# Shared-expert sums 2 to 7 on ScalarE and GpSimd instead of VectorE, in a fused token mixer and mixture-of-experts layer

## The chip, the cores and the metric

The kernel runs on one core of one Trainium2 chip, in one launch. The metric is the device time of one execution in microseconds (us), taken as the median of three runs. Five instruction streams work side by side on the core: TensorE (PE; its weight loads are listed as PEld), VectorE (DVE), ScalarE (ACT), GpSimd (POOL) and SyncE (SP), which here issues DMAs. They meet only at semaphores.

## The reference, cut to what matters

The layer is a token mixer (a state-space branch and a windowed attention branch), a LayerNorm that gives x1, and a mixture of experts over x1. The change touches the place where x1 and the shared expert start the accumulator into which the routed experts are then added:

```python
def moe_ffn(x, router_w, router_bias, w_gate, w_up, w_down, sh_gate, sh_up, sh_down):
    ...                                   # x2 = x1 as 1024 tokens x 1024
    routed, _ = lax.scan(expert_block, jnp.zeros_like(x2), ...)
    shared = swiglu(x2, sh_gate, sh_up, sh_down)
    return (routed + shared).reshape(B, L, D)

x = layer_norm(DEEPNORM_ALPHA * x + mix, ln1_g[l], ln1_b[l])              # x1
ffn = moe_ffn(x, ...)
x = layer_norm(DEEPNORM_ALPHA * x + ffn, ln2_g[l], ln2_b[l])
```

So the accumulator in DRAM begins as ALPHA * x1 + shared(x1), 1024 x 1024 in float32.

## The kernel before

Routing and the shared expert stand in `project_and_route`, the routed experts in `experts`. `project_and_route` returns one function for each engine, and `experts` calls these first in its own five streams, so that each engine runs straight on from routing into the loop over experts. The order on each engine is the order in which the code is written; there is no scheduler.

**The shared expert's last product.** The 1024 tokens are eight shares of 128. `down(s)` on PE multiplies the hidden rows of share `SHARES[s]` by the down weights: twelve matmuls of 128x512 into two banks of PSUM (`ps_s`, one pair of banks for even s, the other for odd s). `add_share(s)` on DVE then makes ALPHA * x1 + PSUM in one instruction of 128x1024 (L2560) and counts `acc_ready`. `down(s)` for s of 2 and more waits until the sum of s-2 has read its banks. x1 comes from `back`, four slots of 128x1024: shares 0 and 1 still lie in SBUF, 2 and 3 are loaded early, 4 to 7 are loaded back from DRAM (`load_back`) into the slot that the share four places before has left. The x1 rows lie in chunk order, so this input is read with a step of 128 elements (`by_chunk`). The sum goes to `acc`, four slots too; shares 4 to 7 write into slots 2, 3, 0 and 1 and must wait until the earlier share's store to DRAM (`acc_out`) has landed. SP stores each sum when it is counted, issues the load back, after the fourth store the down weights of expert item 0, and after the eighth all three weights of item 1 (`load_weights`).

**The items.** Expert work goes in items of up to 192 rows of one expert. Before an item can be gathered DVE must select its rows (`select`: 16 comparisons), PE sums the selection (`sums`), DVE turns the sums into row numbers (`indices`, counted by `idx_made`), and POOL gathers (`gather`: three indirect DMAs in this stage). Items 0, 1 and 2 are selected between the share sums on DVE: select 0, sums 0 and 1, indices 0, select 1, sums 2 and 3, indices 1, select 2, sums 4 to 7. On PE `sums` of item 0 stands after `down(1)` and that of item 1 after `down(3)`.

**The first item.** When the shares have left PSUM, PE turns the gathered rows (`turn_rows`), ACT copies them, and the item's first products (L2776, called gate and up below) begin. ACT splits the down weights into a high part in two pieces (`split_hi`, L2827) and DVE takes the low part of each piece, `split_lo`, one subtraction of two SBUF inputs a piece (L2895). After that DVE reads its loop bounds, keeps item 0's numbers, makes the indices of item 2, selects item 3 and only then makes item 0's hidden rows (L2920), without which PE can't start item 0's second product (L2792). On ACT, `split_hi` of item 1 stands ahead of the copies of item 1's rows and waits for the down weights of item 1.

POOL does nothing between the pieces of the gates and the first gather, and nothing between the second gather and that of item 2 but hold for the stores.

Of the kernel before, what the change touches and what calls it, by code (L numbers as in the profile page):

```python
# [19 lines left out]
ALU = mybir.AluOpType  # L20
ACT = mybir.ActivationFunctionType
# [6 lines left out]
NT = L // P  # L28
# [14 lines left out]
CAP = 192  # L43
# [8 lines left out]
ALPHA = 2.0 ** 0.25  # L52
# [1772 lines left out]
def by_row(t):  # L1825

    return t.rearrange("p (q k) -> p q k", k=KD)


def by_chunk(t):  # L1830

    return t.rearrange("p (k q) -> p q k", k=KD)
# [129 lines left out]
def project_and_route(nc, m, cst, io, merged, it, scr, out_first):  # L1962
# [5 lines left out]
    with ExitStack() as stack:  # L1968
# [67 lines left out]
                 "logits_done", "logits_copied", "r_done", "score", "mask", "pos_done", "cnt_done", "over", "place_done",  # L2036
# [4 lines left out]
         logits_done, logits_copied, r_done, score_ready, mask_ready, pos_done, cnt_done, over_ready, place_done,  # L2041
# [7 lines left out]
        it.shares = acc_ready  # L2049
# [9 lines left out]
        def routing_sync(sp):  # L2059
# [43 lines left out]
            for i in range(NT):  # L2103
                sp.wait_ge(acc_ready, i + 1)
                sp.dma_start(acc_d[:, SHARES[i], :], acc[acc_at(i)]).then_inc(acc_out[acc_at(i)], 16)
                if i < 4:
                    load_back(i + 4)
                if i == 3:
                    load_weights(sp, io, it, 0, 0, (2,))
# [4 lines left out]
        def routing_pool(pool):  # L2114
# [34 lines left out]
            for n in range(2):  # L2149
                it.gather(pool, n, n, CAP)  # L2150

        def routing_tensor(pe, read_end):
# [54 lines left out]
            def down(s):  # L2207
                if s >= 2:
                    pe.wait_ge(acc_ready, s - 1)
                tile = slice(P * SHARES[s], P * SHARES[s] + P)  # L2210
                for half in range(2):
                    for c in range(2):
                        ins = mm3(pe, ps_s[:, 2 * (s % 2) + half, :], h_hi[:, c, tile], h_lo[:, c, tile],
                                  d_hi[:, c, 512 * half:512 * half + 512], d_lo[:, c, 512 * half:512 * half + 512], c == 0, c == 1)
                    if half:
                        ins.then_inc(dn_done, 1)
                    if s >= 2 and len(ends) < len(WIDTHS):
                        ends.append(read_end(pe, len(ends)))
# [55 lines left out]
            for s in range(NT):  # L2274
                down(s)
                if s == 1 or s == 3:
                    it.sums(pe, ps_it, s // 2, CAP)
            return ends

        def routing_scalar(act):  # L2280
# [70 lines left out]
            for n in range(4):  # L2351
                act.wait_ge(gu_done, n + 1)
                if n:
                    act.wait_ge(h_made, n)
                act.activation(silu[:, :], ps_s[:, 2 * (n % 2), :], ACT.Silu).then_inc(silu_made, 1)
                if n == 0:
                    split_hi(2, d_hi, d_raw, ld_d)
                act.wait_ge(h_made, n + 1)
                act.activation(h_hi[:, n // 2, 512 * (n % 2):512 * (n % 2) + 512], h[:, :], ACT.Copy).then_inc(h_hi_made, 1)

        def routing_vector(dve):
# [190 lines left out]
            def add_share(s):  # L2552
                dve.wait_ge(dn_done, s + 1)
                if s < 2:
                    dve.wait_ge(turned, 2 * NT)
                else:
                    dve.wait_ge(ld_back[slot_at(s)], 16 * (s // 4 + (1 if slot_at(s) >= 2 else 0)))
                if s >= 4:
                    dve.wait_ge(acc_out[acc_at(s)], 16)
# [5 lines left out]
            dve.wait_ge(pieces_made, 1)  # L2565
            it.select(dve, chi, 0, CAP)
            add_share(0)
# [3 lines left out]
            add_share(2)  # L2571
            add_share(3)
            it.indices(dve, chi, ps_it, 1, 1)
            it.select(dve, chi, 2, CAP)
            for s in range(4, NT):
                add_share(s)
# [15 lines left out]
def experts(nc, m, cst, io, scr, it, ln2, merged, out, routing):  # L2592
# [6 lines left out]
    with ExitStack() as stack:  # L2599
# [59 lines left out]
        with nc.Block() as block:  # L2659
# [77 lines left out]
            def _(pe):  # L2737
# [69 lines left out]
                pe.wait_ge(it.shares, NT - 1)  # L2807
# [3 lines left out]
                pe.wait_ge(it.shares, NT)  # L2811
# [294 lines left out]
```

## Time and profile before

| | us |
|---|---|
| median of three runs (lowest, highest) | 2015.89 (2015.21, 2017.33) |
| the profiled execution, its own time | 2014.82 |
| its span, first to last instruction | 2013.1 |
| PE busy in the span | 1932.9 (96%) |
| DVE busy | 1113.8 (55%) |
| ACT busy | 761.6 (38%) |
| POOL busy | 545.8 (27%) |

Times in the rows are microseconds from the start of the span. The stage that the change touches runs from about 1134 us (the first `down`) to about 1189 us (the first product of item 1). A row of a timeline tells start, length, engine, source line, operation, and what is written from what; in brackets stands how long the engine was idle just ahead of it and what ended that. "issue" there is a wait for nothing that the profile shows. DMAs are issued by one engine and run by themselves, so their rows on SP and POOL are the issue alone.

### The profile page before, as it was taken

Reading aid. Unit: us, or ns where it says so; the run is one execution under the profiler, and the core shown is the slowest. Engines: PE = TensorE matmul, PEld = TensorE weight load, DVE = VectorE, ACT = ScalarE, POOL = GpSimd, SP = SyncE. Lnnn points to the kernel's source line nnn. Section 1 sums busy time; section 2 is a strip of 40 time slices with the busy share of each in tenths; the row PEclk is TensorE's granted clock in tenths of the full one; section 3 lists DMA queues with packets and bytes.
Section 4 is the critical chain, followed back from the end, with each engine's and each line's share of the span. In section 5 each row is a group of like instructions: output and inputs, shape, how many; then the busy total and the mean of one; then the engine's idle time right before and its main releaser. Section 6 shows DMA issues by size and latency. Waiting matters only on the chain.

```text
span 2013.1 us, 38535 instructions
## 1 busy us (share of the span) xinstructions
PE 1932.9 (96%) x12659; PEld 1676.2 (83%) x12659; DVE 1113.8 (55%) x3378; ACT 761.6 (38%) x1495; POOL 545.8 (27%) x894
## 2 busy tenths in 40 slices
PE   8999999999999999999999989999999999999991
PEld 8778889888988778888787779888988889998981
DVE  6735663565366553232657755555555556666654
ACT  3424551554244541111544033333334444333334
POOL 7365565000023300000100224433444442222210
PEclk9999999999999999999999999999999999999996
DMA  5521312212334421110331489999999999999995
GB/s 171 119 79 53 85 48 74 64 49 58 95 91 116 137 71 49 46 47 16 127 141 63 157 309 299 318 324 316 314 328 333 333 320 369 369 370 343 347 337 192
DMA packets 173654, 376.35 MB, mean 187 GB/s; under 512 B 24724, under 2 KB 115764, under 8 KB 148720
## 3 DMA queue, kind: packets, MB, share of 16 engines
q1 hardware_dynamic: 147568, 307.82, 42.4%
q0 software_dynamic: 25408, 67.16, 14.8%
q8 instruction: 58, 0.95, 0.2%
q14 instruction: 44, 0.36, 0.1%
q10 hardware_dynamic: 576, 0.05, 0.0%
HBM read 322.29 MB, written 63.14 MB: 191 GB/s over the span
## 4 chain that ended last, share of the span: by engine, by line
PE 37%; DMA 10%; DVE 2%; ACT 1%; issue 1%; DVEq 0%; POOLq 0%; POOL 0%; SPq 0%; ACTq 0%
PE ps_gu L2776 18%; DMA scr_acc<-y_main,out_idx 7%; PE ps_ye L92 2%; PE ps_wo L92 2%; PE ps_wo L93 2%; PE ps_wo L94 2%; PE ps_ye L94 2%; PE ps_ye L93 2%; PE ps_gu L2745 2%; DMA w_raw<-in_exp_w_up 2%; PE ps_ye L2792 2%; DMA x_main<-scr_x,idx 1%; PE ps_xt L2753 0%; PE ps_xt L1940 0%; ACT x_main L2997 0%
## 5 line engine op out<-in xcount | busy, mean ns | idle before, releaser
L2776 PE MATMUL ps_gu<-xe,w_raw 128*128 128x136 f32 (+7 forms) x4096 | 502.6, 283 | 2.0 <-DMA w_raw<-in_exp_w_up 2.0
L2776 PEld LDWEIGHTS ps_gu<-xe,w_raw 128*128 128x128 f32 x4096 | 490.9, 191 | 2.7 <-DMA w_raw<-in_exp_w_up 2.5
L2718 POOL DMA_INDIRECT scr_acc<-y_main,out_idx x64 | 99.5, 1555 | 277.3 <-DMA scr_acc<-y_main,out_idx 147.8
L1198 ACT ACTIVATE w_raw_first<-w_raw_first,o_stage 128x128 f32<-128x128 f32 (+1 forms) x192 | 86.3, 450 | 199.6 <-DVE o_stage L1144 198.8
L2895 DVE TENSOR_TENSOR w_lo<-w_raw,w_hi 128x1024 fp32r<-128x1024 f32 x128 | 150.4, 1216 | 2.2 <-ACT w_hi L2827 2.2
L2827 ACT ACTIVATE w_hi<-w_raw 128x1024 fp32r<-128x1024 f32 x128 | 127.9, 1048 | 28.4 <-DMA w_raw<-in_exp_w_down 28.3
L2865 ACT ACTIVATE y_main<-ps_ye,gate 128x512 f32<-128x512 f32 (+2 forms) x128 | 88.0, 688 | 115.8 <-PE ps_ye L94 115.8
L2712 POOL DMA_INDIRECT scr_acc<-y_rest,out_idx x38 | 66.8, 1757 | 216.1 <-ACT y_rest L2859 202.6
L2920 DVE TENSOR_TENSOR e_h<-e_silu,ps_gu 128x128 f32<-128x128 f32 (+7 forms) x128 | 37.2, 291 | 141.4 <-PE ps_gu L2776 138.4
L2847 ACT ACTIVATE e_silu<-ps_gu 128x128 f32<-128x128 f32 (+7 forms) x128 | 36.0, 282 | 206.7 <-PE ps_gu L2776 173.9
L92 PE MATMUL ps_ye<-w_hi,e_h_hi 128*128 128x512 f32 (+2 forms) x256 | 106.8, 417 | 0.3 <-DVE e_h_lo L2924 0.2
L1930 DVE TENSOR_SCALAR e_sel<-e_slots,e_place 128x256 bf16<-128x256 bf16 (+1 forms) x520 | 105.1, 282 | 0.0
L94 PE MATMUL ps_ye<-w_hi,e_h_lo 128*128 128x512 f32 (+2 forms) x256 | 100.3, 392 | 0.0
L93 PE MATMUL ps_ye<-w_lo,e_h_hi 128*128 128x512 f32 (+2 forms) x256 | 100.0, 390 | 0.0
L1356 POOL TENSOR_TENSOR o_stage<-o_stage,att_wts 128x512 f32<-128x512 f32 x8 | 8.8, 1097 | 296.0 <-DVE att_wts L1346 296.0
L1914 POOL DMA_INDIRECT x_main<-scr_x,idx x64 | 68.6, 1072 | 74.7 <-issue 49.1
L1095 PEld LDWEIGHTS ps_mixer<-merged,w_raw_first 128*128 128x128 f32 x560 | 78.3, 192 | 10.4 <-ACT w_raw_first L1207 1.8
L1095 PE MATMUL ps_mixer<-merged,w_raw_first 128*128 128x64 f32 x560 | 85.6, 261 | 1.1 <-DVE w_raw_first L1152 1.1
L1157 DVE COPY o_stage<-ps_mixer 128x64 f32<-128x64 f32 x192 | 42.5, 221 | 76.4 <-PE ps_mixer L1095 76.0
L92 PE MATMUL ps_mixer<-xT_hi,w_hi_first 128*128 128x512 f32 x192 | 79.1, 412 | 3.1 <-DVE merged L631 2.4
L92 PE MATMUL ps_mixer<-v_w_hi,xT_hi 128*128 128x512 f32 x192 | 79.8, 415 | 2.2 <-DVE merged L922 2.0
L913 DVE TENSOR_TENSOR v_w_lo<-v_w_raw,v_w_hi 128x512 fp32r<-128x512 f32 x48 | 33.4, 698 | 83.4 <-ACT v_w_hi L909 83.4
(518 smaller groups left out, 4680.1 us busy)
## 6 DMA issues: line engine op xcount, KB each, us to landing
w_raw<-in_exp_w_gate SPq DMA_DIRECT2D x64, 1024.0 KB
w_raw<-in_exp_w_up SPq DMA_DIRECT2D x64, 1024.0 KB
w_raw<-in_exp_w_down SPq DMA_DIRECT2D x64, 1024.0 KB
w_raw_first<-in_w_in SPq DMA_DIRECT2D x24, 512.0 KB
v_w_raw<-in_w_in SPq DMA_DIRECT2D x48, 256.0 KB
scr_att<-o_stage SPq DMA_DIRECT2D x16, 264.0 KB, 3.0
att_prev<-scr_att SPq DMA_DIRECT2D x16, 264.0 KB, 4.5
merged<-in_x_cols SPq DMA_DIRECT2D x8, 512.0 KB, 8.3
```

The source lines that it names most:

```text
L92: eng.matmul(out, lh, rh, start=first, stop=False, skip_group_check=True)
L93: eng.matmul(out, lh, rl, start=False, stop=False, skip_group_check=True)
L94: return eng.matmul(out, ll, rh, start=False, stop=last, skip_group_check=True)
L1095: ins = pe.matmul(ps_o[:, w % 2, 0:DH], probs_T[:, w % 2, P * j:P * j + P], v_cur[:, kb, P * hp + DH * h2:P * hp + DH * h2 + DH], start=(j ...
L1198: act.activation(probs[:, w % 2, 0:n], probs[:, w % 2, 0:n], ACT.Exp, scale=-1.0, bias=o_stage[:, blk, at + 1:at + 2], accum_out=o_stage[: ...
L1914: pool.indirect_dma_start(out=self.x_main[j][0:rows, :], out_offset=None, in_=self.x_rows[0], in_offset=bass.IndirectOffsetOnAxis(ap=self. ...
L1930: ins = dve.tensor_scalar(self.sel[:, s, 0:slots], self.slots[:, 0:slots], self.place[:, s:s + 1], None, ALU.is_equal)
L2718: pool.indirect_dma_start(out=acc_rows[0], out_offset=bass.IndirectOffsetOnAxis(ap=out_idx[j][0:rows, 0:1], axis=0), in_=y_main[j][0:rows, ...
L2776: ins = pe.matmul(ps_gu[:, 2 * w + c, 0:width], w3(raw[j][w])[:, k, P * c:P * c + P], xT[:, k, 0:width], start=(k == 0), stop=(k == KD - 1))
L2827: act.activation(piece_of(hi[j], piece), piece_of(raw[j][DOWN], piece), ACT.Copy).then_inc(hi_made, 1)
L2865: act.activation(y_main[j][0:rows, 512 * half:512 * half + 512], ps_y[0:rows, half, :], ACT.Copy, scale=gate[j][0:rows, 0:1]).then_inc(y_e ...
L2895: tt(piece_of(lo[j], piece), piece_of(raw[j][DOWN], piece), piece_of(hi[j], piece).bitcast(F32), ALU.subtract).then_inc(lo_made, 1)
```

## The change

Sums 0 and 1 stay on DVE as they were. For shares 2 to 7 the one DVE instruction becomes three: ACT multiplies the loaded x1 by ALPHA in place (`scale`), ACT copies the PSUM banks to `acc`, and POOL adds the scaled x1 to `acc` in place, reading x1 with the same step of 128 elements. Three new semaphores count these: `share_scaled`, `share_copied` and `share_summed`. PE's wait for free banks is now for the copy (from share 2 on), and so is its wait ahead of the first item. SP's stores wait for POOL's add. Only the copy now waits for the earlier store out of the same `acc` slot.

On DVE sum 0 moves ahead of the first selection. On PE the `sums` of items 0 and 1 move behind `down(2)` and `down(4)`. On POOL the adds of shares 2 and 3 stand between the gathers of items 0 and 1, and those of 4 to 7 behind the second gather.

```diff
@@ project_and_route
-        it.shares = acc_ready
+        BY_DVE = 2
+        it.share_copied, it.copied_shares = share_copied, NT - BY_DVE
+        released = lambda s: (acc_ready, s + 1) if s < BY_DVE else (share_copied, s + 1 - BY_DVE)
+        summed_at = lambda s: (acc_ready, s + 1) if s < BY_DVE else (share_summed, s + 1 - BY_DVE)
+        acc_free = lambda s: [(acc_out[acc_at(s)], 16)] if s >= 4 else []
+        back_loaded = lambda s: (ld_back[slot_at(s)], 16 * (s // 4 + (1 if slot_at(s) >= 2 else 0)))
@@ routing_sync
-                sp.wait_ge(acc_ready, i + 1)
+                sp.wait_ge(*summed_at(i))
@@ routing_pool
-            for n in range(2):
-                it.gather(pool, n, n, CAP)
+            def add_share(s):
+                pool.wait_ge(share_copied, s + 1 - BY_DVE)
+                rows = by_row(acc[acc_at(s)])
+                pool.wait_ge(share_scaled, s + 1 - BY_DVE)
+                pool.tensor_tensor(rows, by_chunk(back[slot_at(s)]), rows, ALU.add).then_inc(share_summed, 1)
+            it.gather(pool, 0, 0, CAP)
+            for s in range(BY_DVE, 4):
+                add_share(s)
+            it.gather(pool, 1, 1, CAP)
+            for s in range(4, NT):
+                add_share(s)
@@ routing_tensor
             def down(s):
                 if s >= 2:
-                    pe.wait_ge(acc_ready, s - 1)
+                    pe.wait_ge(*released(s - 2))
...
-                if s == 1 or s == 3:
-                    it.sums(pe, ps_it, s // 2, CAP)
+                if s == 2 or s == 4:
+                    it.sums(pe, ps_it, s // 3, CAP)
@@ routing_scalar, behind the last piece of the hidden rows
+            def scale(s):
+                act.wait_ge(*back_loaded(s))
+                act.activation(back[slot_at(s)], back[slot_at(s)], ACT.Copy, scale=ALPHA).then_inc(share_scaled, 1)
+            for s in (BY_DVE, BY_DVE + 1):
+                scale(s)
+            for s in range(BY_DVE, NT):
+                act.wait_ge(dn_done, s + 1)
+                for sem, value in acc_free(s):
+                    act.wait_ge(sem, value)
+                act.activation(acc[acc_at(s)], ps_s[:, 2 * (s % 2):2 * (s % 2) + 2, :].rearrange("p h n -> p (h n)"),
+                               ACT.Copy).then_inc(share_copied, 1)
+                if s + 2 < NT:
+                    scale(s + 2)
@@ routing_vector
+            add_share(0)
             it.select(dve, chi, 0, CAP)
-            add_share(0)
             add_share(1)
             it.indices(dve, chi, ps_it, 0, 0)
             it.select(dve, chi, 1, CAP)
-            add_share(2)
-            add_share(3)
             it.indices(dve, chi, ps_it, 1, 1)
             it.select(dve, chi, 2, CAP)
-            for s in range(4, NT):
-                add_share(s)
@@ experts, the first item on PE
-                pe.wait_ge(it.shares, NT - 1)
+                pe.wait_ge(it.share_copied, it.copied_shares - 1)
...
-                pe.wait_ge(it.shares, NT)
+                pe.wait_ge(it.share_copied, it.copied_shares)
```

POOL, from the first gather on: `x_main`, `x_rest` and `x_rest_more` are the rows gathered for an item, and `wo_raw` and `merged` hold the slots of `acc`, `sh_raw` and `merged` those of `back`.

```order
 L1914 DMA x_main<-scr_x,idx 128x1024
 L1918 DMA x_rest<-scr_x,idx 128x256
 L1918 DMA x_rest_more<-scr_x,idx 128x256
+L2159 TENSOR_TENSOR wo_raw<-sh_raw,wo_raw 128x1024 x2
 L1914 DMA x_main<-scr_x,idx 128x1024
 L1918 DMA x_rest<-scr_x,idx 128x256
 L1918 DMA x_rest_more<-scr_x,idx 128x256
```

Two adds now stand ahead of the second gather; four more follow it, ahead of everything that POOL does for the items.

DVE, around the indices of item 0 (L1953 is their first instruction, L1930 and L1932 the end of a selection):

```order
 L1930 TENSOR_SCALAR e_sel<-e_slots,e_place 128x256
 L1932 TENSOR_SCALAR e_sel_more<-e_slots_more,e_place 128x128
-L2560 SCALAR_TENSOR_TENSOR merged<-merged,ps_wo 128x1024 x2
+L2585 SCALAR_TENSOR_TENSOR merged<-merged,ps_wo 128x1024
 L1953 TENSOR_TENSOR e_idx_f<-ps_wo,e_neg_slot 128x3
```

One sum stands there instead of two, the other having moved ahead of the selection; ahead of the indices of item 1 and behind the last selection none is left.

ACT, behind the shared expert's last hidden rows, where before the copies of the first item's rows came next:

```order
+L2378 ACTIVATE sh_raw<-sh_raw 128x1024 x2
+L2386 ACTIVATE wo_raw<-ps_wo 128x1024
+L2378 ACTIVATE merged<-merged 128x1024
+L2386 ACTIVATE wo_raw<-ps_wo 128x1024
+L2378 ACTIVATE merged<-merged 128x1024
+L2386 ACTIVATE wo_raw<-ps_wo 128x1024
+L2378 ACTIVATE sh_raw<-sh_raw 128x1024
+L2386 ACTIVATE wo_raw<-ps_wo 128x1024
+L2378 ACTIVATE sh_raw<-sh_raw 128x1024
+L2386 ACTIVATE merged<-ps_wo 128x1024 x2
```

Twelve instructions are new; the scaling of share s+2 always stands behind the copy of share s.

## Rows read from the trace of the kernel before

**Rows 1.** Stretches: length, busy (count) of PE, PEld, DVE, ACT, POOL; PEclk, DMA share, GB/s

```profile
1134.00:1170.00 36.00, 28.66 (x186) 22.57 (x184) 27.43 (x80) 2.77 (x6) 6.31 (x6) 0.95 0.82 304
1170.00:1200.00 30.00, 28.35 (x218) 26.66 (x216) 16.95 (x70) 9.63 (x17) 10.92 (x9) 1.00 0.91 302
```

**Rows 2.** Timeline of PE: first `down`, `down(6)`, rows of item 0, gate and up, second product, item 1

```profile
1134.45 0.50 PE L92 MATMUL ps_wo<-wo_hi 128*128 128x512 f32 x1
...
1160.01 0.50 PE L92 MATMUL ps_wo<-wo_hi 128*128 128x512 f32 x1 [1.62 <-DVE wo_raw L2560]
...
1165.63 1.03 PE L2745 MATMUL ps_gu<-ident,x_main 128*128 128x128 f32 x8
...
1169.92 10.65 PE L2776 MATMUL ps_gu<-xe,w_raw 128*128 128x192 f32 x64
...
1183.31 1.93 PE L2792 MATMUL ps_ye<-w_raw,e_h 128*32 128x256 f32 x32 [1.65 <-issue]
...
1188.80 10.65 PE L2776 MATMUL ps_gu<-xe,w_raw 128*128 128x192 f32 x64
```

**Rows 3.** Timeline of DVE, the same stretch

```profile
1139.90 3.80 DVE L2560 SCALAR_TENSOR_TENSOR merged<-merged,ps_wo 128x1024 f32<-128x1024 f32 x2
...
1144.41 0.16 DVE L1959 TENSOR_TENSOR idx<-e_idx_f 128x3 int32<-128x3 f32 x1
...
1149.08 3.76 DVE L2560 SCALAR_TENSOR_TENSOR wo_raw<-sh_raw,ps_wo 128x1024 f32<-128x1024 f32 x2
...
1169.95 2.36 DVE L2895 TENSOR_TENSOR w_lo<-w_raw,w_hi 128x1024 fp32r<-128x1024 f32 x2 [2.18 <-ACT w_hi L2827]
1176.21 0.17 DVE L2913 COPY out_idx<-idx 128x3 int32<-128x3 int32 x1 [3.90 <-issue]
...
1182.86 0.35 DVE L2920 TENSOR_TENSOR e_h<-e_silu,ps_gu 128x192 f32<-128x192 f32 x1
```

**Rows 4.** Timeline of POOL: first and last DMA of the first gather

```profile
1145.59 1.32 POOL L1914 DMA_INDIRECT x_main<-scr_x,idx  x1 [29.79 <-issue]
...
1148.53 0.99 POOL L1918 DMA_INDIRECT x_rest_more<-scr_x,idx  x1 [0.30 <-issue]
```

**Rows 5.** POOL's two-input instructions by line: ns min/median/max, first and last start, shapes

```profile
L1357 POOL TENSOR_TENSOR att_prev<-att_prev,att_wts x8: 1906/1916/2247, 569.3 to 685.2; 128x1024 f32<-128x1024 f32 x8
L1358 POOL TENSOR_TENSOR att_prev<-att_prev,o_stage x8: 1276/1292/1622, 571.3 to 687.1; 128x512 f32<-128x512 f32 x8
L1808 POOL TENSOR_TENSOR scan_prod<-scan_fac,states x127: 348/356/1250, 96.1 to 344.3; 128x64 f32<-128x64 f32 x127
L1809 POOL TENSOR_TENSOR states<-states,scan_prod x127: 266/272/1041, 96.6 to 344.8; 128x32 f32 x127
```

**Rows 6.** POOL and DVE side by side at 1108 us; L2447 over its four runs

```profile
1108.88 1.19 POOL L2144 TENSOR_TENSOR ln_shift<-merged 128x512 f32<-128x512 f32 x1
...
1108.97 1.65 DVE L2447 TENSOR_TENSOR wo_lo<-ln_junk,wo_hi 128x512 fp32r<-128x512 f32 x1 [0.70 <-ACT wo_hi L2359]
...
1111.63 3.06 POOL L2144 TENSOR_TENSOR ln_shift<-ln_shift,merged 128x512 f32<-128x512 f32 x1
...
L2447 DVE TENSOR_TENSOR wo_lo<-ln_junk,wo_hi x4: 692/1027/1652, 1109.0 to 1133.7; 128x512 fp32r<-128x512 f32 x4
```

**Rows 7.** SP's last two stores and w_down of item 1; landing of scr_acc, then scr_x

```profile
1165.14 2.98 SPq L2105 DMA_DIRECT2D scr_acc<-merged  x2
...
1169.82 0.38 SPq L2589 DMA_DIRECT2D w_raw<-in_exp_w_down  x1
...
DMA to landing us min/median/max: 2.6/3.9/5.7
...
DMA to landing us min/median/max: 4.1/6.3/6.6
```

**Rows 8.** ACT: `split_hi` of item 1, and a group: busy, mean ns | idle before

```profile
1178.92 2.01 ACT L2827 ACTIVATE w_hi<-w_raw 128x1024 fp32r<-128x1024 f32 x2 [3.19 <-DMA w_raw<-in_exp_w_down]
...
L2871 ACT ACTIVATE xe<-ps_gu 128x512 f32<-128x512 f32 x2 | 1.1, 594 | 33.0 <-PE ps_gu L2745 33.0
```

More of the change, by code:

```diff
@@ L2035, in project_and_route @@
                  "ld_rows", "turned", "x_hi", "x_lo", "ld_r", "ld_b", "ld_d", "r_hi", "r_lo", "sh_hi", "sh_lo",
-                 "logits_done", "logits_copied", "r_done", "score", "mask", "pos_done", "cnt_done", "over", "place_done",
+                 "logits_done", "logits_copied", "r_done", "score", "mask", "share_copied", "share_scaled", "share_summed", "pos_done", "cnt_done", "over", "place_done",
                  "place_ready", "tab_done", "tab_ready", "gates", "pieces", "gu_done", "silu", "h", "h_hi", "h_lo", "dn_done", "acc",
@@ L2040, in project_and_route @@
          ld_rows, turned, x_hi_made, x_lo_made, ld_r, ld_b, ld_d, r_hi_made, r_lo_made, sh_hi_made, sh_lo_made,
-         logits_done, logits_copied, r_done, score_ready, mask_ready, pos_done, cnt_done, over_ready, place_done,
+         logits_done, logits_copied, r_done, score_ready, mask_ready, share_copied, share_scaled, share_summed, pos_done, cnt_done, over_ready, place_done,
          place_ready, tab_done, tab_ready, gates_ready, pieces_made, gu_done, silu_made, h_made, h_hi_made, h_lo_made, dn_done, acc_ready,
@@ L2553, in add_share @@
                 dve.wait_ge(dn_done, s + 1)
[L2554 to L2559, printed above, removed]
+                dve.wait_ge(turned, 2 * NT)
                 dve.scalar_tensor_tensor(out=by_row(acc[acc_at(s)]), in0=by_chunk(back[slot_at(s)]), scalar=ALPHA,
```

## The prediction

> **What bounds the kernel now.** I read the busy time by stretches first. From 1134 to 1170 us, the stage of the change, PE is busy 28.66 of 36 us; from 1170 to 1200 us, the first items, 28.35 of 30 [rows 1], and over the whole span 96%. So PE paces the loop over items, and what shifts PE at items 0 and 1 shifts the end by as much: the loads of later items wait for PE to free their buffers, so no work that began earlier can absorb a shift. The question is only when PE passes that point.
>
> PE's timeline gives the marks: first `down` at 1134.45, `down(6)` at 1160.01 behind a wait of 1.62 us for a sum on DVE, rows of item 0 at 1165.63, gate and up at 1169.92, item 0's second product at 1183.31 behind a wait of 1.65 us, and item 1's gate and up at 1188.80 [rows 2]. The profile calls that last wait "issue", but DVE's second hidden half ran from 1182.86 to 1183.21 [rows 3], just ahead of it: PE waits there for DVE. DVE's way to this point is a chain without slack: `split_lo` ends at 1172.31, loop bounds and loop setup take until 1176.21, then come the indices, a selection and the hidden rows [rows 3]. PE starts the second product 11.0 us after the end of `split_lo`. A second mark is `split_hi` of item 1 on ACT, which waited 3.19 us for the down weights of item 1 and started when they landed, at 1178.92 [rows 8].
>
> **What a GpSimd add costs.** No row shows this add (128x1024, two SBUF inputs, one with a step of 128 elements). From below: 1.92 us for 128x1024 where one input is a broadcast (L1357). With two full inputs in runs, 1.29 us for 512 elements (L1358). The scan's two lines read an operand with a long step, 0.356 us for 64 elements and 0.272 for 32 [rows 5]: 2.62 ns an element and 0.19 us fixed, so 2.88 us for 1024. With the same fixed part L1358 gives 2.15 ns an element, 2.39 us for 1024 in runs. From above: on DVE the strided sum costs 1.90 us (half of 3.80) against 1.18 (half of 2.36) for two inputs in a row [rows 3], a ratio of 1.61; 2.39 x 1.61 = 3.85. I take 2.88, since its rows are GpSimd's own with a long step, and keep 1.92 to 3.85.
>
> Here a page speaks against that price. The Trainium skill, "GPSIMD Engine Reference", section "Performance pitfalls for Q7 kernels", says that a read step over 8 bytes costs about 2.9 instead of 1.9 cycles an element, half as much again. Laid on the 2.39 us that would be an estimated 3.5 us an add; the rows of the scan, whose step is as long, show a smaller toll, and the case in which the page is right is a rival below.
>
> **Part 1, up to the first item's products.** Sum 0 goes first: PE's `down` lasts 2.81 us (1160.01 to 1165.63 holds two), so the first product is there at 1137.3 and the sum ends at about 1139.3. A selection takes 4.5 us (1144.57 to 1149.08), so select 0 ends at 1143.8, sum 1 at 1145.7, and the indices (0.87 us from 1143.70 to 1144.57) at 1146.6, 2.0 us later than now [rows 2, 3]. The gather ends 4.95 us after the indices (1144.57 to 1149.52) [rows 3, 4], so at 1151.6. Add 2 then runs to 1154.5 and add 3 to 1157.4.
>
> PE meanwhile runs `down(2)` to `down(5)` with small waits, since these wait for copies on ACT: 512 elements out of PSUM take 0.594 us, 1024 between that and twice it; as a 1024-element piece out of SBUF takes 1.0 (two in 2.01) I take 1.0, for the scaling too [rows 8]. Then the path closes through DRAM: copy 4 writes the `acc` slot of share 2, so it waits for add 2 and the landing of its store, 3.9 us (2.6 to 5.7) [rows 7]. Store 2 lands at 1158.4, copy 4 ends at 1159.4, `down(6)` at 1162.2. Load 6 lands at about 1160, between 4.1 and 6.6 us after its issue [rows 7], its scaling ends at 1161; store 3 lands at 1161.3, copy 5 ends at 1162.3, `down(7)` at 1165.1, copy 7 at 1166.2. Before, the rows were turned at 1165.63. So item 0's gate and up begin at about 1169.5, 0.4 us earlier. With landings at the ends of their ranges it is 1.5 us either way. All of the 7 us of idle PE in this stage could be had only if POOL and DRAM were not in this path.
>
> **Part 2, what POOL's adds do to DVE.** The second gather starts behind add 3 and behind indices 1, some of which read two SBUF inputs and come between the adds: 1157.8, plus 4.95 gives 1162.7. Adds 4 to 7 would end at 1165.6, 1168.5, 1171.4 and 1174.3. `split_lo` becomes ready at about 1169.9. POOL and DVE clash when both read SBUF with two inputs: L2447 takes 0.69 us alone and 1.65 beside the POOL add that began 0.09 us ahead of it; and the POOL add queued behind a long DVE subtraction takes 3.06 instead of 1.19 us [rows 6]. One waits for the whole of the other, and the one that waited goes next. So the first piece waits for add 6 and runs from 1171.4 to 1172.6, add 7 to 1175.5, the second piece to 1176.7. That is 4.4 us later than 1172.31. Nothing hides it: the chain to the hidden rows had no slack, and PE's own gain of 0.4 us is swallowed, since PE then waits longer at the second product. If the phase falls otherwise (add 6 ending just ahead of 1169.9, or add 5 just behind it) it is 2.4 to 2.9 us.
>
> **Part 3, what is queued behind the last add.** SP's last store now waits for add 7, and the weights of item 1 are issued behind that store. Before, the last store was issued at 1167.8 (0.3 us ahead of 1168.12), w_down at 1169.82, and it landed at 1178.92: 11.1 us in all [rows 7, 8]. From 1175.5 that gives 1186.6. On ACT, `split_hi` (2.0) and then five copies of 512 elements or fewer stand ahead of item 1's products, at 0.594 each at most 3.0 [rows 8]: 1191.6, against 1188.8 + 4.4 = 1193.2 by part 2. So it is covered, by 1.6 us; with a dearer add the cover is gone.
>
> What else moves costs nothing: POOL's next gather (item 2) is needed only at the end of item 1's products, and item 2's weights have their own slack of some 10 us.
>
> **The sum.** -0.4 on PE's own path, +4.4 through DVE, +2.8 through the weights; the latest decides: **+4.4 us**. The profiled execution took 2014.82 us, 1.07 below the median of the three runs; set on the median of 2015.89 this is **2020.3 us**. Its own range, from the phase and from 2.6 to 3.2 us an add, is +2.4 to +6.5. About 0.2% (4.0 us) is what a measurement of this kernel tells from no change, so the forecast lies at that edge.
>
> **The rivals.**
> *No clash, not slower.* If add 7 ends ahead of 1169.9, `split_lo` is free and DVE, with no sums 4 to 7 to make, goes as early as ACT allows. From 1151.6 to 1169.9 there is room for the indices and the second gather (5.4 us) and six adds of 2.15 us: that is the turning point. For it speaks L1357 (1.92), against it that L1357 has only one full input and no long step [rows 5]. Adds of 1.92 also bring Part 1 forward by about 1 us: -1.5 us, 2014.4. The most there is to win is these 1.5 and what is left of the 1.65 us wait, so even this hardly passes 4.0.
> *Steps cost nothing.* Adds of 2.39 us: the last ends at about 1171.4, only it clashes, the second piece ends at 1173.7: +1.4 us, 2017.3. For it: POOL's tile in runs; against: the scan's slope.
> *The dear add.* At 3.5 to 3.85 us, adds 2 and 3 end at 1158.6 to 1159.3, add 7, with one or both pieces between, at 1180.3 to 1182.4; the weights of item 1 land at 1191.4 to 1193.5 and ACT's queue lets PE into item 1 at 1196.4 to 1198.5: +7.6 to +9.7, 2023.5 to 2025.6. For it: DVE's toll for the step; against: the scan. The page's rule named above falls here, at the lower end.
> *TensorE's clock.* In the stage with PE's waits the granted clock averages 0.95, in the next 1.00 [rows 1]; the new wait of some 4 us ahead of `down(6)` may lower it further. It would delay Part 1 by 1 to 2 us, which Part 2 covers; it is in the range, not a case.
>
> **How the numbers follow.** Forecast 0.50, of which 0.28 over +4.0; steps free 0.20; dear add 0.18; no clash 0.12, of which 0.04 beyond -4.0 by something that I don't see. Faster 0.04, same 0.22 + 0.20 + 0.08 = 0.50, slower 0.28 + 0.18 = 0.46. The range leaves out the upper half of the dear add and the lower half of no clash: 2014.3 to 2024.5.
>
> **What would show it.** In the new trace: POOL's adds near 2.9 us; the first gather about 2 us later; a wait of some 4 us on PE ahead of `down(6)`, ended by ACT; gate and up of item 0 within 1.5 us of 1169.9; L2895 stretched to two or three times 1.18 us beside a POOL add; PE's wait ahead of item 0's second product grown from 1.65 to about 6 us; w_down of item 1 issued about 8 us later. The forecast is wrong if the adds take under 2.15 us or don't block `split_lo`, or if the loop absorbs a shift.

## The result, and the profile after

The changed kernel takes 2019.37 us (median; 2015.26 to 2026.89) against 2015.16 us (2011.70 to 2019.76) for the kernel before on the same chip: a ratio of 1.0018, 95% interval 1.0011 to 1.0026, or some 3.6 us more (the medians differ by 4.2). The forecast was 4.4 us more. The sum came out right, but its largest term for a reason other than the one given.

Executions start this stage at slightly different times, so the marks below are counted from the last small step ahead of it, the cast of `item_e` on DVE (at 1134.56 in the profile before, 1133.97 in the one after). The two profiled executions took 2014.82 and 2017.22 us, 2.4 apart, so the marks tell where time goes, and the ratio how much.

| us from that cast | before | after |
|---|---|---|
| rows of item 0 turned on PE | 31.07 | 31.40 |
| gate and up of item 0 begin | 35.36 | 39.06 |
| second product of item 0 begins | 48.75 | 52.47 |
| gate and up of item 1 begin | 54.24 | 57.97 |

Up to the turned rows 0.3 us is lost; 3.4 us more are lost between these and gate and up, and the 3.7 stay. The timeline of PE in the changed kernel (columns as in [rows 2], which are the same marks before):

```profile
1157.05 0.79 PE L92 MATMUL ps_wo<-wo_hi 128*128 128x512 f32 x1 [3.64 <-ACT wo_raw L2386]
...
1162.34 0.63 PE L92 MATMUL ps_wo<-wo_hi 128*128 128x512 f32 x1
...
1172.37 0.38 PE L1940 MATMUL ps_xt<-e_info,e_sel 128*128 128x6 bf16 x8 [4.03 <-DVE e_sel_more L1932]
1173.03 12.39 PE L2797 MATMUL ps_gu<-xe,w_raw 128*128 128x192 f32 x64
...
1186.44 1.93 PE L2813 MATMUL ps_ye<-w_raw,e_h 128*32 128x256 f32 x32
```

The new wait is the 4.03 us ahead of L1940, the `sums` of item 2, which stand ahead of item 0's gate and up. It was ended by a selection on DVE. DVE's own timeline shows the selection's last comparison stretched, and POOL's what ran beside it:

```profile
1150.96 4.85 DVE L1956 TENSOR_TENSOR e_idx_f<-e_idx_f,e_dummy 128x3 f32<-128x3 f32 x1
...
1160.13 12.11 DVE L1932 TENSOR_SCALAR e_sel_more<-e_slots_more,e_place 128x128 bf16<-128x128 bf16 x1
1172.16 2.35 DVE L2916 TENSOR_TENSOR w_lo<-w_raw,w_hi 128x1024 fp32r<-128x1024 f32 x2
...
1176.89 0.17 DVE L2934 COPY out_idx<-idx 128x3 int32<-128x3 int32 x1 [2.38 <-issue]
```

```profile
1150.03 5.75 POOL L2159 TENSOR_TENSOR wo_raw<-sh_raw,wo_raw 128x1024 f32<-128x1024 f32 x2
1157.12 1.00 POOL L1914 DMA_INDIRECT x_main<-scr_x,idx  x1 [1.34 <-DVE idx L1959]
...
1159.74 1.01 POOL L1918 DMA_INDIRECT x_rest_more<-scr_x,idx  x1 [0.30 <-issue]
1160.76 5.80 POOL L2159 TENSOR_TENSOR wo_raw<-merged,wo_raw 128x1024 f32<-128x1024 f32 x2
1166.51 5.67 POOL L2159 TENSOR_TENSOR merged<-sh_raw,merged 128x1024 f32<-128x1024 f32 x2
```

A 128x3 addition of 0.16 us took 4.85, until adds 2 and 3 were both done. The last of item 2's sixteen comparisons, 0.24 us as a rule, took 12.11: it ended when all four adds had ended. No semaphore stands between the two, so the streams do not meet at semaphores alone. The comparison began 0.63 us ahead of add 4, beside the last DMA instruction of the second gather, and at its usual length would have been done ahead of the add; what held it for these first tenths is not shown. So the loss hangs on tenths of a microsecond: it is in the profiles of e3 and e5 below too, but not in that of e4, which has the same code up to add 4. In how many of the 20 executions it struck is not known. `split_lo` came behind and was held by nothing.

The second loss is in the clock (columns as in [rows 1]):

```profile
1155.00:1163.00 8.00, 5.95 (x14) 4.68 (x15) 7.18 (x22) 4.24 (x5) 6.03 (x5) 0.57 0.93 293
...
1169.00:1175.00 6.00, 2.63 (x30) 2.64 (x31) 5.51 (x3) 1.65 (x2) 3.17 (x2) 0.56 0.57 202
1175.00:1180.00 5.00, 5.00 (x27) 5.00 (x27) 1.64 (x13) 0.33 (x1) 0.00 (x0) 0.84 0.97 395
```

The first row is the stretch of `down(6)`. Around and behind the wait for the comparison (the other two rows) the granted clock averages 0.56 and then 0.84, where it was 1.00 before [rows 1]; gate and up last 12.39 us instead of 10.65. So 3.70 (start) + 1.74 (length) - 1.65 (the old wait ahead of the second product, now gone) = 3.8, against 3.7 measured.

### The profile page after: what moved, and what is told of

Its sections match the earlier page's. It is cut to its first block, busy times and chain, and to the rows that moved or that the text cites. A ratio compares the mean times of both kernels' runs of the same rounds, so it can differ in the third digit from the quotient of the medians.

```text
span 2015.4 us, 38551 instructions
## 1 busy us (share of the span) xinstructions
PE 1933.6 (96%) x12659; PEld 1677.2 (83%) x12659; DVE 1122.0 (56%) x3372; ACT 774.5 (38%) x1507; POOL 562.6 (28%) x900
## 4 chain that ended last, share of the span: by engine, by line
PE 44%; DMA 4%; DVE 2%; ACT 1%; issue 0%; DVEq 0%; SPq 0%; POOLq 0%; ACTq 0%
PE ps_gu L2797 23%; PE ps_ye L92 3%; DMA w_raw<-in_exp_w_up 3%; PE ps_ye L94 3%; PE ps_ye L93 3%; PE ps_gu L2766 2%; PE ps_wo L92 2%; PE ps_wo L94 2%; PE ps_wo L93 2%; PE ps_ye L2813 2%; DVE e_sel_more L1932 1%; PE ps_xt L1940 1%; ACT x_main L3018 0%; PE ps_xt L2774 0%; ACT x_main L3010 0%; PE ps_xt L1943 0%
## 5 line engine op out<-in xcount | busy, mean ns | idle before, releaser
L1930 DVE TENSOR_SCALAR e_sel<-e_slots,e_place 128x256 bf16<-128x256 bf16 (+1 forms) x520 | 105.0, 279 | 0.1
```

The costliest lines, as they stand in the source:

```text
L1930: ins = dve.tensor_scalar(self.sel[:, s, 0:slots], self.slots[:, 0:slots], self.place[:, s:s + 1], None, ALU.is_equal)
```

## The experiments

Theory A: the loss is POOL's adds, which hold DVE. Against it: the way of a share through DRAM (B), item 1's weights, issued 5.0 us later on the common count (C), the new order alone (D). E and F, formed on the way, concern DVE's entry into the loop. The table gives each kernel's ratio to the kernel before, and from its one profiled execution the four marks of the table above (a single profile differs from its kernel's median by up to 3.2 us, and by 5.0 in e10, whose cast came 4.5 us later than that of the kernel before).

| kernel | ratio, 95% interval | turned | gate and up 0 | second | gate and up 1 |
|---|---|---|---|---|---|
| e1_hold | 1.0009 (1.0000 to 1.0018) | 30.32 | 34.65 | 49.04 | 56.37 |
| e2_order | 1.0029 (1.0018 to 1.0040) | 37.48 | 41.78 | 55.19 | 60.69 |
| e3_room | 1.0020 (1.0011 to 1.0029) | 32.39 | 39.10 | 52.75 | 58.25 |
| e4_gap | 1.0016 (1.0007 to 1.0025) | 29.65 | 33.98 | 47.97 | 59.85 |
| e5_early | 1.0022 (1.0011 to 1.0034) | 30.27 | 39.14 | 53.48 | 58.98 |
| e6_hold_early | 1.0019 (1.0009 to 1.0029) | 30.90 | 35.25 | 51.47 | 59.68 |
| e7_four | 1.0005 (0.9995 to 1.0014) | 27.29 | 33.41 | 48.90 | 54.43 |
| e8_vector_adds | 1.0009 (1.0000 to 1.0018) | 24.73 | 29.06 | 48.52 | 55.27 |
| e9_vector_only | 0.9985 (0.9973 to 0.9996) | 27.84 | 32.17 | 46.16 | 51.70 |
| e10_before_bounds | 1.0001 (0.9992 to 1.0010) | 31.03 | 35.37 | 50.02 | 55.52 |
| e11_vector_bounds | 0.9996 (0.9979 to 1.0013) | 24.72 | 29.08 | 44.92 | 51.72 |
| e12_copies_only | 0.9981 (0.9972 to 0.9990) | 27.69 | 32.02 | 46.11 | 51.63 |

**e1_hold**, POOL waits for the selection that it had overtaken:

```diff
+            pool.wait_ge(it.sel_ready, 3)
             for s in range(4, NT):
                 add_share(s)
```

> The changed kernel with one wait more: GpSimd waits for item 2's selection (16 comparisons on VectorE) before its add 4. Theory A, the loss is item 2's last comparison, which is held from 1160.13 to 1172.24 us by GpSimd's four adds of 2.9 us back to back, and TensorE's wait of 4.03 us for it ahead of item 0's gate and up products: the comparison takes 0.24 us again and ends at about 1160.4, the adds start some 0.3 us later, gate and up start at about 1169.6 instead of 1173.0 and last 10.7 us instead of 12.4, because TensorE no longer idles ahead of them. split_lo is still held until about 1172.5 and the second product waits a little for what comes after it, so 2 to 3 us come back: 2016.4 to 2017.4, ratio to the kernel before 1.0000 to 1.0010. Theory B, the way of a share through DRAM (copy 4 waits for store 2, TensorE waits 3.64 us at down(6)): nothing changes, 2019.4, ratio 1.0018. Theory C, item 1's weights are issued 4.4 us later on the SyncE queue: nothing changes either, or 0.3 us more.

Gate and up begin 4.4 us earlier than in the changed kernel, ahead even of the kernel before; 1.1 of the 4.4 were there at the turned rows, and 3.3 are the comparison, which took 0.24 us here. That shows what it cost. But only half of the time comes back, and the intervals of the two ratios overlap: item 1's products are still 2.1 us late. The rows are below, with those of e4.

**e2_order**, the order of the change with all eight sums on DVE (`BY_DVE = NT`, nothing on ACT or POOL):

> The order of the changed kernel alone: the first sum ahead of the selection and the item sums a share later, with all eight sums on VectorE as in the kernel before, nothing on ScalarE or GpSimd. Theory A (the loss is GpSimd's adds): 2015 to 2016.3, ratio 0.9995 to 1.0005. Theory D (the new order delays gather 0 and the chain behind it): ratio 1.0010 to 1.0020, as the whole change.

Theory A missed here, and D asked too little: the order alone costs 5.8 us by the ratio. `sums` of item 1 now stand behind `down(4)`, which waits for sum 2 on DVE and then runs at the low clock (0.50 granted from 1151 to 1157 us); and DVE, with indices 1 next in its order, idles for these sums where it had none to wait for before. The row of PE, then that of DVE:

```profile
1151.55 0.80 PE L92 MATMUL ps_wo<-wo_hi 128*128 128x512 f32 x1 [4.02 <-DVE wo_raw L2584]
```

```profile
1157.72 0.16 DVE L1953 TENSOR_TENSOR e_idx_f<-ps_wo,e_neg_slot 128x3 f32<-128x3 f32 x1 [4.37 <-PE ps_wo L1943]
```

So in this order the sums out of PSUM on DVE cost time, and ACT's copies are worth far more than the prediction saw (e12). Whether the copies would do better or worse in the old order no run shows.

**e3_room**, two buffers that are free by then as `acc` slots of shares 4 and 5, so that copies 4 and 5 wait for no store:

```diff
+        acc = acc + [junk[:, :], gain[:, :]]
-        acc_at = lambda i: (0, 1, 2, 3, 2, 3, 0, 1)[i]
+        acc_at = lambda i: (0, 1, 2, 3, 4, 5, 0, 1)[i]
-        acc_free = lambda s: [(acc_out[acc_at(s)], 16)] if s >= 4 else []
+        acc_free = lambda s: [(acc_out[out_at(s)], 16)] if s >= 6 else []
```

(`out_at` keeps the old numbers for the stores' semaphores.)

> The changed kernel with two SBUF buffers more for shares 4 and 5, so that copies 4 and 5 wait for no store. Theory B (way through DRAM): TensorE's wait of 3.64 us at down(6) goes, the rows of item 0 are turned 3.5 us earlier, and so is everything behind them: 2016, ratio 1.0000. Theory A: the wait at down(6) goes and the rows are turned by about 1162, but item 2's last comparison is still held by GpSimd's adds 4 to 7, which start after gather 1 at 1160.8 as before, so TensorE waits 7 to 8 us instead of 4.0 ahead of the sums of item 2, which still stand at about 1172.4: 2019 to 2020, ratio 1.0016 to 1.0022.

B falls as the decider: nothing is won. The wait did not go, it moved on by one share. On ACT copy 5 stood behind the scaling of share 6, whose x1 was still on its way from DRAM:

```profile
1161.41 1.06 ACT L2379 ACTIVATE sh_raw<-sh_raw 128x1024 f32<-128x1024 f32 x1 [7.17 <-DMA sh_raw<-scr_x]
```

**e4_gap**, a gap between adds 4 to 7:

```diff
             for s in range(4, NT):
+                if s > 4:
+                    pool.wait_ge(share_summed, s - BY_DVE)
                 add_share(s)
```

> The changed kernel with GpSimd's adds 4 to 7 not back to back: ahead of adds 5, 6 and 7 GpSimd waits until its own add before has signalled its end. Theory A1 (the comparison that waits gets the port as soon as no add is queued right behind the one that ends): the comparison is held for one add instead of four, to about 1163.9, split_lo behind it is held for one add too, TensorE's wait ahead of item 0's gate and up goes as with a wait for the selection, 2 to 3 us come back: ratio 1.0000 to 1.0010. Theory A2 (GpSimd keeps the port for as long as it has adds to do, with a short gap too): the comparison lasts 12 us or more again, ratio 1.0018 to 1.0022.

The ratio lies between the two theories' ranges and decides nothing. The comparison happened to end just ahead of add 4 here, so it says nothing of the gap, but `split_lo` does. Its first piece met add 6 in e1, without a gap (DVE, then POOL):

```profile
1169.03 4.70 DVE L2917 TENSOR_TENSOR w_lo<-w_raw,w_hi 128x1024 fp32r<-128x1024 f32 x1 [8.24 <-ACT w_hi L2849]
...
1169.80 2.84 POOL L2159 TENSOR_TENSOR merged<-sh_raw,merged 128x1024 f32<-128x1024 f32 x1
```

and in e4, with one:

```profile
1168.32 2.97 DVE L2918 TENSOR_TENSOR w_lo<-w_raw,w_hi 128x1024 fp32r<-128x1024 f32 x1 [7.58 <-ACT w_hi L2850]
1175.28 0.17 DVE L2936 COPY out_idx<-idx 128x3 int32<-128x3 int32 x1 [0.20 <-issue]
...
1170.28 3.72 POOL L2159 TENSOR_TENSOR merged<-sh_raw,merged 128x1024 f32<-128x1024 f32 x1
```

Without a gap add 7 went straight on, in 2.84 us, and the piece that had waited since 1169.03 came only after it and ended at 1173.73. With a gap the piece got in behind add 6 and was done at 1171.29, and add 7 waited for it (3.72 us). A1 holds in this one instance with a gap; e6 and e7, without one, are as e1: both pieces together took 5.42 and 7.08 us there, and ended 2.2 us behind add 7. The time did not come back, for item 1's weights were now late. PE's next long wait was for rows of item 1 that ACT copies behind the split of those weights, 1.75 us in e1 and 4.08 us in e4:

```profile
1187.07 0.44 PE L2775 MATMUL ps_xt<-ident,x_rest_more 128*128 128x128 f32 x2 [1.75 <-ACT xe L2858]
```

```profile
1188.29 0.69 PE L2776 MATMUL ps_xt<-ident,x_rest_more 128*128 128x128 f32 x2 [4.08 <-ACT xe L2859]
```

ACT had waited for the landing of item 1's down weights until 1184.26 and 1185.48.

**e5_early and e6_hold_early**, item 1's weights ahead of the last four stores, without and with e1's wait:

```diff
                 if i == 3:
                     load_weights(sp, io, it, 0, 0, (2,))
-            load_weights(sp, io, it, 1, 1, (0, 1, 2))
+                    load_weights(sp, io, it, 1, 1, (0, 1, 2))
```

> The changed kernel with one move on SyncE's queue: item 1's three weight loads are issued right behind item 0's down weights, ahead of the stores of shares 4 to 7, instead of behind them. Theory A (item 2's held comparison decides while it is there, and item 1's weights stay covered): they land some 12 us earlier, by about 1171, and nothing else moves: 2019 to 2020, ratio 1.0016 to 1.0020. Theory C (the later weights are the loss): 2015.5 to 2016.5, ratio 1.0000 to 1.0005.

> GpSimd's wait for item 2's selection ahead of add 4, and item 1's weights issued ahead of the stores of shares 4 to 7. With the wait alone the stage up to item 1's products was 2.1 us longer than before, 1.75 us of it TensorE's wait for rows of item 1 that ScalarE copied behind the split of the late weights. If that is the second loss: the wait of 1.75 us goes and 0.2 to 0.6 us are left, 2015.5 to 2016.5, ratio 1.0000 to 1.0004. If loads issued earlier only share the DMA queues with the stores and with item 0's down weights, or another wait stands next: ratio 1.0008 to 1.0012, as with the wait alone.

C falls as the sole cause: alone the move wins nothing. With the hold it removed the wait for ACT and put a worse one in its place, and the ratio lies above both ranges expected. Between `split_lo` and the next instruction DVE was idle for 3.78 us (the row is e6's) where e1 had 1.51, the second product waited 4.29 us, and PE ran at the low clock behind that (0.50 granted from 1186 to 1190 us).

```profile
1178.71 0.17 DVE L2935 COPY out_idx<-idx 128x3 int32<-128x3 int32 x1 [3.78 <-issue]
```

**e7_four**, e6 with e3's buffers and with ACT's copies 4 and 5 ahead of its scaling of share 6:

> As the last (the wait, the early weights), and two buffers more for shares 4 and 5, with ScalarE's copies 4 and 5 ahead of its scaling for share 6, so that neither waits for a store or a load. If the way through DRAM is the next loss: TensorE's wait of 3.6 us at down(6) goes, rows of item 0 are turned 3 to 4 us earlier. Item 0's gate and up then start 3 us earlier; split_lo is held by the adds until about 1172.5 on the clock of the changed kernel, and the loop's bounds and setup on VectorE run beside that, so that the second product comes 1.5 to 3 us earlier: ratio 0.9985 to 0.9995. If the way through DRAM hides behind GpSimd's adds: ratio 0.9998 to 1.0004.

Rows turned 3.8 us earlier than in the kernel before, gate and up 2 us earlier, and yet the second product as before, 48.90: the weaker outcome, or a little worse. Once more DVE's step behind `split_lo` set the time (41.9 us from the cast, before 41.65).

**e8_vector_adds**, e7 without POOL: the adds on DVE, which also does the scaling in the same instruction (the diffs of e9, e12, e3 and e5 together, but with sums 2 and 3 behind indices 1):

> ScalarE copies sums 2 to 7 out of PSUM as in the changed kernel, but scales nothing; VectorE scales and adds from SBUF in one instruction, GpSimd adds nothing; sums 2 and 3 behind item 1's indices, 4 to 7 behind item 2's selection; the two buffers more and the early weights as in the last. If GpSimd's adds are the loss and the copies are worth having: TensorE waits for no sum behind down(2), rows of item 0 are turned by about 1161, split_lo ends at about 1169, the second product comes 3 to 5 us earlier: ratio 0.9975 to 0.9988. If what bounds the stage is VectorE's own work (30 us of sums, selections and indices in a row): split_lo ends as late as in the kernel before, ratio 0.9995 to 1.0005.

Gate and up begin 6.3 us earlier than before, the second product 0.2. `split_lo` ended at 1170.64, 1.65 us earlier than before on the common count, and then:

```profile
1176.13 0.17 DVE L2938 COPY out_idx<-idx 128x3 int32<-128x3 int32 x1 [5.50 <-issue]
...
1183.06 3.19 PE L2817 MATMUL ps_ye<-w_raw,e_h 128*32 128x256 f32 x32 [3.75 <-issue]
```

Early rows on PE are worth little while DVE is late, and behind the 3.75 us of idling the second product ran at a low clock (0.67 granted from 1183 to 1187 us; 3.19 us for what takes 1.93).

**e9_vector_only**, the change with one part undone, the adds on DVE instead of POOL:

```diff
@@ routing_pool
-            for s in range(BY_DVE, 4):
-                add_share(s)
             it.gather(pool, 1, 1, CAP)
-            for s in range(4, NT):
-                add_share(s)
@@ routing_vector
+            def add_copied(s):
+                dve.wait_ge(share_copied, s + 1 - BY_DVE)
+                rows = by_row(acc[acc_at(s)])
+                dve.wait_ge(share_scaled, s + 1 - BY_DVE)
+                dve.tensor_tensor(rows, by_chunk(back[slot_at(s)]), rows, ALU.add).then_inc(share_summed, 1)
             it.select(dve, chi, 1, CAP)
+            for s in (2, 3):
+                add_copied(s)
             it.indices(dve, chi, ps_it, 1, 1)
             it.select(dve, chi, 2, CAP)
+            for s in range(4, NT):
+                add_copied(s)
```

> The changed kernel with one part undone: the six adds stand on VectorE (plain adds from SBUF, 2 and 3 behind item 1's selection, 4 to 7 behind item 2's), GpSimd makes none; copies, scaling, order, buffers and the place of item 1's weights stay as changed. Theory A (the loss is GpSimd's adds, which hold VectorE and end late): an add takes 1.2 to 2.0 us, nothing is held, gate and up of item 0 start at about 1169.5 on the clock of the changed kernel, the weights of item 1 are issued 3 us earlier than there: ratio 0.9995 to 1.0006. Theory B (way through DRAM, which this kernel keeps): ratio 1.0013 to 1.0020.

Better than theory A asked: faster than the kernel before, by 0.15%, and 6.3 us shorter in this stage than with POOL's adds. That settles that POOL's adds are the loss: everything else of the change stayed. It does not part what they cost by holding DVE from what they cost by ending late, for the rows of item 0 are turned 3.6 us earlier too. DVE's adds and PE's waits:

```profile
1149.94 3.96 DVE L2595 TENSOR_TENSOR wo_raw<-sh_raw,wo_raw 128x1024 f32<-128x1024 f32 x2
...
1158.98 3.94 DVE L2595 TENSOR_TENSOR wo_raw<-merged,wo_raw 128x1024 f32<-128x1024 f32 x2
```

```profile
1156.08 0.50 PE L92 MATMUL ps_wo<-wo_hi 128*128 128x512 f32 x1 [0.56 <-ACT wo_raw L2382]
...
1166.69 10.65 PE L2803 MATMUL ps_gu<-xe,w_raw 128*128 128x192 f32 x64
...
1180.68 1.93 PE L2819 MATMUL ps_ye<-w_raw,e_h 128*32 128x256 f32 x32 [2.25 <-issue]
```

An add takes 1.97 us, no less than the old sum out of PSUM (1.90), so DVE does no less work. What is won is that PE waits for a copy of 1.02 us on a free engine and not for DVE to come round to the sum. The wait at `down(6)` fell from 3.64 to 0.56 us although copy 4 still waits for a store: share 2 is added in 1.98 us behind select 1 instead of in 2.9 us behind a gather.

**e10_before_bounds**, on the kernel before, tests the step that puzzled in e4 to e8:

```diff
+                kinds, rest_pairs, pairs = classes(dve)
                 split_lo(0, 0)
-                kinds, rest_pairs, pairs = classes(dve)
```

> The kernel before with one move on VectorE's queue: the loop bounds of the items are read ahead of item 0's split_lo instead of behind it. In the kernel before 3.90 us lie between split_lo's end and the next instruction. Theory E (they are the reading of the bounds, in series): 2 to 3.9 us of them go, VectorE has its indices and selection done earlier, TensorE's wait of 1.65 us ahead of the second product goes, and the rest hides behind TensorE's own work: ratio 0.9990 to 0.9994. Theory F (they are the entry into the loop, whose instructions have to be loaded): they stay or move with it, ratio 0.9997 to 1.0003.

```profile
1176.31 2.36 DVE L2895 TENSOR_TENSOR w_lo<-w_raw,w_hi 128x1024 fp32r<-128x1024 f32 x2 [4.10 <-issue]
1178.59 0.16 DVE L2913 COPY out_idx<-idx 128x3 int32<-128x3 int32 x1
```

By the trace E holds: the idle time moved with the reading of the bounds, 4.10 us ahead of `split_lo` and none behind it, and DVE was through 2.1 us earlier. The run is no faster all the same; its ratio lies in F's range. In this profile PE's granted clock was 0.50 from 1174 to 1180 us and gate and up lasted 13.63 us, behind idle time much like that of the kernel before (there 1.00 and 10.65). This execution was the slowest of its eleven, and whether the others do that was not tried.

```profile
1174.00:1180.00 6.00, 6.00 (x39) 6.00 (x36) 3.30 (x10) 1.39 (x3) 0.00 (x0) 0.50 0.99 357
```

**e11_vector_bounds**, e8 with e10's move and item 0's down weights loaded behind share 1's store:

> The kernel with scaled adds on VectorE, the two buffers more and the early weights, and two moves more: the loop bounds are read ahead of item 0's split_lo, and item 0's down weights are loaded behind share 1's store instead of share 3's (ScalarE waited 4.53 us for them). There, gate and up of item 0 started 6.3 us earlier than in the kernel before, but VectorE went on after split_lo only 5.50 us later, and the second product came no earlier. Theory E (reading the bounds): split_lo ends 2 to 4 us earlier, VectorE goes on right behind it, the second product comes 4 to 7 us earlier: ratio 0.9970 to 0.9982. Theory F (entry into the loop): only split_lo's own gain, at most 3 us: ratio 0.9988 to 1.0004.

By the ratio in F's range, with an interval wide enough to reach E's. By the trace part of each: DVE goes on right behind `split_lo`, as E has it, but `split_lo` itself ended 2.0 us later than in e8, not earlier. The second product came 3.8 us earlier than before, of which 2.5 are left at item 1, since it ran at a low clock again (0.63 granted from 1180 to 1184 us; 3.24 us behind a wait of 3.96).

**e12_copies_only**, e9 with the scaling undone too:

```diff
@@ routing_scalar
-            for s in (BY_DVE, BY_DVE + 1):
-                scale(s)
...
-                if s + 2 < NT:
-                    scale(s + 2)
@@ routing_vector, add_copied
-                dve.wait_ge(share_scaled, s + 1 - BY_DVE)
-                dve.tensor_tensor(rows, by_chunk(back[slot_at(s)]), rows, ALU.add).then_inc(share_summed, 1)
+                dve.wait_ge(*back_loaded(s))
+                dve.scalar_tensor_tensor(out=rows, in0=by_chunk(back[slot_at(s)]), scalar=ALPHA, in1=rows,
+                                         op0=ALU.mult, op1=ALU.add).then_inc(share_summed, 1)
```

> The kernel with the six adds on VectorE, and one part more of the change undone: ScalarE scales nothing, VectorE scales and adds in one instruction that reads x1 and ScalarE's copy from SBUF. What is left of the change is the order and ScalarE's six copies out of PSUM. An instruction of this kind took 1.92 to 2.03 us in the kernel with scaled adds, a plain add 1.98, so VectorE's work is the same; ScalarE has 6 us less to do and its copies stand behind no scaling that waits for a load, which can bring copies 4 to 6 up to 1 us forward. If the copies are what the stage gains by: ratio 0.9978 to 0.9992. If the scaling on ScalarE counts for something on VectorE: 0.9992 to 1.0005.

As expected, and the lowest ratio of all, if not clear of e9's: 2011.55 us against 2015.51. The scaled add costs the same (3.91 us for two), so ACT's scaling bought nothing.

```profile
1156.47 3.91 DVE L2591 SCALAR_TENSOR_TENSOR wo_raw<-merged,wo_raw 128x1024 f32<-128x1024 f32 x2
```

## Why the prediction was right, and where not

**The price of an add** was right: 2.84 to 2.93 us against 2.88, so the scan's long step was the row to go by. The estimate of 3.5 us from the Trainium skill, "GPSIMD Engine Reference", section "Performance pitfalls for Q7 kernels", was not seen here.

**Part 1** had the path right (PE's wait ahead of `down(6)` was 3.64 us for "some 4") and its sum partly by luck: rows of item 0 were turned 0.3 us later against a forecast of 0.4 earlier, because two errors cancel. Copy 4 ended 1.8 us earlier than forecast (the first gather came 1.1 us later than before, not 2.0), and `down(6)` took 5.29 us instead of 2.81, at a granted clock of 0.57 from 1155 to 1163 us.

**Part 2** had the mechanism and missed its victim. The prediction laid POOL's adds beside `split_lo` alone. It left select 2 out, 4.5 us of DVE work by its own figure, that must lie between indices 1 and `split_lo`, and so did not see that indices 1, held through adds 2 and 3, push it against add 4. Two sentences failed. "The one that waited goes next", read from two POOL instructions with a gap between them [rows 6], does not hold for adds back to back (e1 against e4). And "POOL and DVE clash when both read SBUF with two inputs" is too narrow: the comparison reads one SBUF tensor and a column of scalars. Of the signs listed, the stretched L2895 and the wait of about 6 us ahead of the second product did not come (2.35 us for the two pieces, and no wait). On the comparison the Trainium skill, "SBUF — State Buffer", section "Who interferes with whom", is wider than the rows I went by: VectorE in a two-port mode contends with GpSimd too, and the loser blocks for the whole instruction. The trace agrees that it blocks, but for four instructions, 12.11 us; that the comparison ran in such a mode no run shows.

**"A chain without slack"**, from `split_lo` to the hidden rows, is the step that would have been wrong even with the right victim. In e4 `split_lo` ended 3.0 us later than before on the common count (1175.08 less 1134.31 is 40.77; 1172.31 less 1134.56 is 37.75), and the instruction behind it came 0.7 us *earlier* (40.97 against 41.65). The 3.90 us of "issue" [rows 3] are DVE reading loop bounds (e10), and that goes on beside an instruction that is held: in e4 0.20 us of it is left. The Trainium skill, "Perfetto Trace Analysis", section "Sequencer Loop", has the sequencer push engine instructions into a queue and start control instructions itself; e4 agrees. Counted from the end of `split_hi`, DVE went on after 6.04 us in e4, and after 5.97 and 6.02 in e9 and e12, where nothing held `split_lo`. So a clash of `split_lo` costs next to nothing (e1: held 3.5 us, second product 0.3 us later than before), and the +4.4 came from this chain only by coincidence of size with the true 3.7.

**Part 3** forecast weights issued 8 us later and covered by 1.6 us. They came 5.0 us later on the common count and were covered, since gate and up were late as well. With the first loss removed they decide (1.75 us in e1, 4.08 in e4): a cover that depends on another loss is none.

**The clock** was put in the range as covered. It was a term: 1.74 us on gate and up, besides the 2.5 us on `down(6)` that Part 1's other error hid. That the wait ahead of gate and up brought the 1.74 is likely but not shown: these products took 10.65 us in e1, without that wait, but 12.33 in e4 and 13.63 in e10, without it too.

**The rival "no clash"** held 1.5 us, and what is left of the 1.65 us wait, to be the most there is to win with POOL's adds in the path. Part 1 says in passing that more could be had without POOL there, and goes no further; e12, without POOL, wins 3.8 us by its ratio, because copies on ACT uncouple PE from DVE's order (e2 is 9 us slower at item 1 with the same order).

## What to carry to other kernels

Freeing PSUM with a copy on an idle engine can pay even if the busy engine's work stays the same, because the producer no longer waits for that engine's order. Before two-input work goes to GpSimd, lay out every VectorE instruction beside it, the small ones too. A gap between GpSimd's instructions can end such a hold after one of them, though in e4 that alone won no time. Idle time marked "issue" may be sequencer work that runs beside a stalled instruction, so it does not add to a delay ahead of it.

## What was not expected of the hardware

- A VectorE instruction held beside GpSimd adds was not let in between adds that follow each other at once: 0.24 us became 12.11 through four adds and 0.16 became 4.85 through two; with a semaphore wait between the adds it got in after one (2.97 us for a piece of 1.18).
- On VectorE a sum with one input at a step of 128 elements costs 1.9 to 2.0 us for 128x1024 whether the other input is in PSUM or SBUF, scaled or not; two inputs in runs cost 1.18.
- DVE's step into the item loop took 5.3 us from the last piece of `split_hi` in the kernel before and in e2, 6.0 to 6.5 in the changed kernel, e1, e3, e4, e9 and e12, and 6.9 to 8.3 in e5 to e8, where item 1's weights were being loaded at that time. Two pairs differ by that move alone: 6.24 us became 7.70 (the changed kernel and e5), and 6.45 became 8.27 (e1 and e6), one profile each. What the loads do to the step is not shown.
